# Three RMS norms moved behind their products, and the way back of the 128-slot experts in two fp32r products

**Trace summary.** How to read it: one execution, slowest core, us unless ns; L and a number is a source line. 1 busy time by engine, 2 the same in 40 slices (tenths; PEclk the granted TensorE clock), 3 DMA queues, 4 the chain that set the end, 5 groups by cost and what they waited for, 6 DMA issues and landing times.

```text
span 1238.6 us, 16228 instructions
## 1 busy us (share of the span) xinstructions
PE 1165.3 (94%) x6551; PEld 857.7 (69%) x6551; DVE 661.1 (53%) x722; ACT 557.6 (45%) x633; POOL 45.2 (4%) x92
## 2 busy tenths in 40 slices
PE   5989889999999999799998999999999989999986
PEld 5979768888879976687835848638658458486351
DVE  4866654445454432588705748318577058474053
ACT  3772453343344465467505637227356047264041
POOL 6010000000000022000000000000000000000000
PEclk8999999999998999999999999999999999999999
DMA  9622349555563522268889999899999899997993
GB/s 301 198 103 70 123 172 369 172 186 187 174 196 110 184 71 71 87 242 314 307 356 420 419 421 421 360 420 419 419 386 418 331 421 418 408 420 317 421 418 121
DMA packets 116928, 352.10 MB, mean 284 GB/s; under 512 B 8096, under 2 KB 55216, under 8 KB 116848
## 3 DMA queue, kind: packets, MB, share of 16 engines
q1 hardware_dynamic: 115552, 347.11, 72.9%
q0 software_dynamic: 1296, 3.90, 1.0%
HBM read 349.93 MB, written 1.05 MB: 283 GB/s over the span
## 4 chain that ended last, share of the span: by engine, by line
PE 84%; DMA 6%; DVE 5%; ACT 3%; issue 1%; SPq 0%; DVEq 0%; ACTq 0%
PE ps L551 20%; PE ps L552 19%; PE ps L553 19%; PE ps L1622 8%; PE ps L1643 6%; DMA arena_c<-in_o_moe_w_dram 4%; PE ps L1567 2%; PE ps L1604 2%; DVE all_lo L1793 2%; DMA arena_a<-in_o_moe_w_dram 1%; PE ps L1579 1%; PE ps L1284 1%; DVE u_act L2196 1%; DMA arena_a<-in_e_w_in_dram 1%; PE ps L1486 1%
## 5 line engine op out<-in xcount | busy, mean ns | idle before, releaser
L1793 DVE TENSOR_TENSOR all_lo<-arena_c,all_hi 128x1408 fp32r<-128x1408 f32 (+1 forms) x120 | 170.8, 1448 | 215.9 <-ACT all_hi L805 215.6
L805 ACT ACTIVATE all_hi<-arena_c 128x1408 fp32r<-128x1408 f32 (+1 forms) x120 | 146.4, 1246 | 244.0 <-DMA arena_c<-in_o_moe_w_dram 198.1
L1793 DVE TENSOR_TENSOR all_lo<-arena_a,all_hi 128x1408 fp32r<-128x1408 f32 (+1 forms) x96 | 138.4, 1471 | 23.6 <-ACT all_hi L805 23.2
L551 PE MATMUL ps<-all_hi,xg_hi 128*128 128x512 f32 (+1 forms) x384 | 145.2, 378 | 2.9 <-ACT u_act L1048 2.9
L552 PE MATMUL ps<-all_lo,xg_hi 128*128 128x512 f32 (+1 forms) x384 | 144.4, 376 | 0.0
L805 ACT ACTIVATE all_hi<-arena_a 128x1408 fp32r<-128x1408 f32 (+1 forms) x96 | 119.2, 1262 | 55.4 <-PE ps L553 35.2
L553 PE MATMUL ps<-all_hi,xg_lo 128*128 128x512 f32 (+1 forms) x384 | 143.7, 374 | 0.0
L551 PE MATMUL ps<-all_hi,x_hi 128*128 128x512 f32 (+1 forms) x336 | 126.1, 375 | 4.9 <-ACT xn L892 2.4
L1786 DVE TENSOR_TENSOR all_lo<-arena_a,all_hi 128x2048 fp32r<-128x2048 f32 x40 | 91.5, 2290 | 61.7 <-ACT all_hi L798 61.7
L552 PE MATMUL ps<-all_lo,x_hi 128*128 128x512 f32 (+1 forms) x336 | 122.6, 365 | 0.0
L553 PE MATMUL ps<-all_hi,x_lo 128*128 128x512 f32 (+1 forms) x336 | 122.5, 364 | 0.0
(11 more groups left out here) (357 smaller groups left out, 1768.2 us busy)
## 6 DMA issues: line engine op xcount, KB each, us to landing
arena_c<-in_o_moe_w_dram SPq DMA_DIRECT2D x136, 704.0 KB, 9.2
arena_a<-in_o_moe_w_dram SPq DMA_DIRECT2D x120, 704.0 KB, 9.0
arena_c<-in_o_moe_w_dram SPq DMA_DIRECT2D x45, 1024.0 KB, 14.7
arena_a<-in_o_moe_w_dram SPq DMA_DIRECT2D x35, 1024.0 KB, 15.7
arena_c<-in_e_ffn_w_dram SPq DMA_DIRECT2D x36, 512.0 KB, 4.9
arena_a<-in_e_ffn_w_dram SPq DMA_DIRECT2D x30, 512.0 KB, 5.0
arena_a<-in_e_w_in_dram SPq DMA_DIRECT2D x24, 512.0 KB, 9.3
arena_a<-in_o_w_qkv_dram SPq DMA_DIRECT2D x12, 512.0 KB, 4.4
```

The costliest lines, as they stand in the source:

```text
L551: pe.matmul(o, a_hi, b_hi, start=first, stop=False)
L805: act.activation(unit(all_hi, st), in_ring(WHERE[v][0] + off, st.size), ACT.Copy).then_inc(hi_done, 1)
L1793: tt(unit(all_lo, st), in_ring(WHERE[v][0] + off, st.size), unit(all_hi, st).bitcast(F32), ALU.subtract).then_inc(lo_done, 1)
```

**Starting point.**

| what | before |
|---|---|
| median of 3 runs | 1238.49 us |
| the profiled execution's own time | 1240.6 us |
| span of that execution | 1238.6 us |
| mean granted clock of TensorE | 0.984 |
| TensorE products busy | 1165.3 us (94%) |
| VectorE busy | 661.1 us (53%) |
| ScalarE busy | 557.6 us (45%) |
| ScalarE's rounding of a whole unit (128x2048) | 1.913 us mean |
| VectorE's normalising of one tile (128x1024) | 1.285 us mean |
| VectorE's copy of half an expert's results (128x512) | 0.691 us |
| ScalarE's copy of the other half | 0.597 us |

**Reference program.**

```python
h = x                                             # (1, 256, 1024) float32
h = h + even_mixer(rmsnorm(h, e_norm1), ...)      # gated MLP and DeltaNet heads, one output projection
h = h + swiglu(rmsnorm(h, e_norm2), w1, w3, w2)   # 1024 -> 2816 -> 1024
h = h + stick_breaking_mixer(rmsnorm(h, o_norm1), w_qkv, w_out)
h = h + moe_swiglu(rmsnorm(h, o_norm2), ...)      # 2 of 8 experts for each token, 1024 -> 2816 -> 1024 each
out = rmsnorm(h, final_norm)

def rmsnorm(x, g): return x * rsqrt(mean(x * x) + EPS) * g
# moe: logits = xn @ w_router; the two largest, their softmax as gates;
#      y = sum over experts e of gate[:, e] * swiglu(xn, w1[e], w3[e], w2[e])
```

**Patch.** Norms 1 and 2 (ahead of the dense feed-forward and of the attention's projection): TensorE transposes `h` itself, half a tile at a time as soon as it is added. The gain is a column for each transposed block, multiplied in while ScalarE and VectorE split eight blocks of 128x256 in place of four of 128x512. The inverse root is applied behind the product: as a scale of the SiLU and of the multiplication behind it, as a scale of the values, and as a row over the tokens (`rstd_row`, made by two small products) in the copies of the queries and keys, which go from ScalarE to VectorE. Norm 3: the router's product takes the transposed `h` and weights that hold the gain; the tokens' own normalising follows while the routing is worked out. The way back of a 128-slot expert: the float32 product becomes two fp32r products of a 0/1 matrix with the high and the low part of the results, and the gate is multiplied in where VectorE adds to `h`.

```diff
-            def norm(k, transposed=True, between=None):
+            def inverse_rms(k):
                 for t in range(TILES):
                     if k:
-                        act.wait_ge(h_ready, TILES * (k - 1) + t + 1)
+                        act.wait_ge(h_ready, 4 * (k - 1) + 2 * t + 2)
                     else:
                         act.wait_ge(ld_x[t], 16)
                     after(act.activation(xn[:, t, :], h[:, t, :], ACT.Square, accum_out=stat[:, k, t:t + 1]))
                     after(act.activation(stat[:, k, 2 + t:3 + t], stat[:, k, t:t + 1], ACT.Ln, scale=1.0 / D, bias=eps_col))
                     act.activation(stat[:, k, 4 + t:5 + t], stat[:, k, 2 + t:3 + t], ACT.Exp, scale=-0.5).then_inc(rinv_ready, 1)
-                if between is not None:
-                    between()
...
+                act.wait_ge(rinv_ready, TILES * (k + 1))
+            def x_evac(k):
+                if k in (1, 2):
+                    for s, c in enumerate(X_ORDER):
+                        act.wait_ge(xnT_done, 4 * k + c // 2 + 1)
+                        if s >= 2:
+                            act.wait_ge(xl_ready, x_count(k, X_ORDER[s - 2]))
+                        act.activation(x_hi[:, c, :], x_piece(k, c), ACT.Copy, scale=gain_of(k, c)).then_inc(xh_ready, 1)
+                    return
...
-            norm(1, between=lambda: split_hi(18))
+            x_evac(1)
+            split_hi(18)
+            inverse_rms(1)
...
-            norm(2, between=lambda: split_hi(A_QKV + SPLITS - 1))
+            x_evac(2)
+            split_hi(A_QKV + SPLITS - 1)
+            inverse_rms(2)
             for i in range(N_QK):
-                used(act, A_QKV + i)
-                src = ps[:, i % 4, :].rearrange("p (c n) -> p c n", c=2)
-                if i < 4:
-                    ins = act.activation(qT[:, 2 * i:2 * i + 2, :], src, ACT.Copy, scale=float(SB_D) ** -0.5)
-                else:
-                    ins = act.activation(kT[:, 2 * i - 8:2 * i - 6, :], src, ACT.Copy)
-                ins.then_inc(act_evac, 1)
                 split_hi(A_QKV + i + SPLITS)
...
-                    pe.wait_ge(xn_ready, TILES * k + t + 1)
-                    for b in range(4):
-                        for c in (2 * b, 2 * b + 1):
-                            at = (c % 2) * SEQ + t * P
-                            last = pe.transpose(ps[:, XT_BANKS[k][b], at:at + P], xn[:, t, c * P:(c + 1) * P], ident[:, :])
-                        if t == TILES - 1:
+                    if k == 0:
+                        pe.wait_ge(xn_ready, t + 1)
+                    for c in range(DC):
+                        if k and c % HC == 0:
+                            pe.wait_ge(h_ready, 4 * (k - 1) + 2 * t + c // HC + 1)
+                        src = h if k else xn
+                        last = pe.transpose(x_piece(k, c)[:, t * P:(t + 1) * P], src[:, t, c * P:(c + 1) * P], ident[:, :])
...
-                    pe.wait_ge(act_evac, 12 + i - 3)
+                    pe.wait_ge(qk_sb, i - 3)
                 project_T(A_QKV + i, i % 4, fresh=2 if i == 0 else None)
-            pe.wait_ge(act_evac, 12 + N_QK)
+                if i == 1:
+                    pe.wait_ge(rinv_ready, 3 * TILES)
+                    for t in range(TILES):
+                        last = mm(ps[:, 4, t * P:(t + 1) * P], stat[:, 2, 4 + t:5 + t].to_broadcast([P, P]), ident[:, :],
+                                  start=True, stop=True)
+                    last.then_inc(rstd_done, 1)
+            pe.wait_ge(qk_sb, N_QK)
...
                     if big(q):
-                        a, y = turn[:, t, :], y_exp[:, hf * 512:(hf + 1) * 512]
+                        for y, first in ((y_hi, True), (y_lo, False)):
+                            last = mm(ps[:, SCAT[q][m], :], turn[:, t, :], y[:, hf * 512:(hf + 1) * 512], start=first, stop=not first)
                     else:
                         rows = slice(hf * SMALL, (hf + 1) * SMALL)
-                        a, y = turn[rows, t, :], y_small[rows, :]
-                    mm(ps[:, SCAT[q][m], :], a, y, start=True, stop=True).then_inc(scat_done, 1)
+                        last = mm(ps[:, SCAT[q][m], :], turn[rows, t, :].bitcast(F32), y_small[rows, :], start=True, stop=True)
+                    last.then_inc(scat_done, 1)
...
-            def norm(k, last=False, between=None):
-                vec.wait_ge(ld_gain[k % 2], 16 * (k // 2 + 1))
-                for t in range(TILES):
-                    vec.wait_ge(rinv_ready, TILES * k + t + 1)
-                    stt(xn[:, t, :], h[:, t, :], stat[:, k, 4 + t:5 + t], gain[:, k % 2, :], ALU.mult, ALU.mult)\
-                        .then_inc(out_ready if last else xn_ready, 1)
-                if between is not None:
-                    between()
-                if not last:
-                    for b in range(4):
-                        vec.wait_ge(xh_ready, 4 * k + b + 1)
-                        cs = slice(2 * b, 2 * b + 2)
-                        tt(x_lo[:, cs, :], ps[:, XT_BANKS[k][b], :].rearrange("p (c n) -> p c n", c=2), x_hi[:, cs, :].bitcast(F32),
-                           ALU.subtract).then_inc(xl_ready, 1)
+            def normalise(k, t):
+                if t == 0:
+                    vec.wait_ge(ld_gain, {0: 16, 3: 32, 4: 48}[k])
+                vec.wait_ge(rinv_ready, TILES * k + t + 1)
+                stt(xn[:, t, :], h[:, t, :], stat[:, k, 4 + t:5 + t], gain[:, 0, :], ALU.mult, ALU.mult)\
+                    .then_inc(out_ready if k == 4 else xn_ready, 1)
+            def x_rest(k):
+                if k in (1, 2):
+                    for c in X_ORDER:
+                        vec.wait_ge(xh_ready, x_count(k, c))
+                        stt(x_lo[:, c, :], x_piece(k, c), gain_of(k, c), x_hi[:, c, :].bitcast(F32), ALU.mult, ALU.subtract)\
+                            .then_inc(xl_ready, 1)
+                    return
...
-            norm(1)
+            x_rest(1)
...
-            norm(2)
-            for i in range(A_QKV + SPLITS - 1, A_QKV + N_QK + SPLITS):
-                split_lo(i)
+            x_rest(2)
+            split_lo(A_QKV + SPLITS - 1)
+            split_lo(A_QKV + SPLITS)
+            vec.wait_ge(rstd_done, 1)
+            after(vec.tensor_copy(rstd_row, ps[:, 4, 0:SEQ]))
+            rstd_2 = rstd_row.unsqueeze(1).to_broadcast([P, 2, SEQ])
+            for i in range(N_QK):
+                used(vec, A_QKV + i)
+                src = ps[:, i % 4, :].rearrange("p (c n) -> p c n", c=2)
+                if i < 4:
+                    ins = stt(qT[:, 2 * i:2 * i + 2, :], src, float(SB_D) ** -0.5, rstd_2, ALU.mult, ALU.mult)
+                else:
+                    ins = tt(kT[:, 2 * i - 8:2 * i - 6, :], src, rstd_2, ALU.mult)
+                ins.then_inc(qk_sb, 1)
+                if i + 1 < N_QK:
+                    split_lo(A_QKV + i + 1 + SPLITS)
...
-            norm(3)
+            x_rest(3)
             vec.wait_ge(lgt_done, 1)
             vec.tensor_copy(logits_T, ps[0:NE, 0, 0:SEQ]).then_inc(lgT_ready, 1)
+            normalise(3, 0)
...
             vec.tensor_reduce(r_small[:, 0], r2[:, 4], AX.X, ALU.add).then_inc(r_d, 1)
+            normalise(3, 1)
...
-                    ins = vec.tensor_copy(y_exp[:, 0:512], ps[:, 6, :])
+                    for hf in range(2):
+                        cs = slice(hf * 512, (hf + 1) * 512)
+                        vec.wait_ge(y_act, y_count(q) - 1 + hf)
+                        tt(y_lo[:, cs], ps[:, 6 + hf, :], y_hi[:, cs].bitcast(F32), ALU.subtract).then_inc(y_vec, 1)
...
-                    tt(h[:, t, cs], h[:, t, cs], ps[:, SCAT[q][m], :], ALU.add).then_inc(scat_added, 1)
+                    stt(h[:, t, cs], ps[:, SCAT[q][m], :], tab[:, 4 + t, q:q + 1], h[:, t, cs], ALU.mult, ALU.add).then_inc(scat_added, 1)
```

More of the change, by code:

```diff
@@ L35, in trunk @@
     CONV_C = e_conv_w.shape[2] // P
+    N_ROWS = KCONV * CONV_C + 1
     CH = 64
@@ L277, in trunk, with gain_of @@
         iota = sb("iota", [P, P])
-        colt = sb("colt", [P, KCONV * CONV_C + 1])
+        colt = sb("colt", [P, N_ROWS + 3 * DC])
+        def gain_of(k, c):
+            return colt[:, N_ROWS + DC * (k - 1) + c:N_ROWS + DC * (k - 1) + c + 1]
         stat = sb("stat", [P, 5, 6])
@@ L348, in trunk @@
         kT = sb("kT", [P, DC, SEQ], stack=odd)
+        assert 2 * NZ + SEQ <= D
         sp_m = sb("sp_m", [P, 2, NZ], stack=odd)
@@ L373, in trunk @@
         hT_lo = sb("hT_lo", [P, 2, 2, SEQ], F32R)
+        dense_end = nc.sbuf_base
         def over(start):
@@ L394, in trunk @@
         sel_w = put("sel_w", [P, TILES, SLOTS])
-        back = put("back", [SLOTS, TILES, P])
+        back = put("back", [SLOTS, TILES, P], F32R)
         assert end[0] <= level_at + 4 * (LEVELS + 1) * P
-        y_exp = over(gain_at + 4 * D)[0]("y_exp", [SLOTS, D])
+        router_tmp = over(gain_at + 4 * D)[0]("router_tmp", [P, D])
+        y_hi = over(gain_at + 4 * D)[0]("y_hi", [SLOTS, D], F32R)
+        y_lo = over(gain_at)[0]("y_lo", [SLOTS, D], F32R)
```

(158 more changed lines are left out.)

61 lines of the change are left out of this document (31 added, 30 removed).

**Estimate beforehand.** TensorE was taken to bound the kernel where the change acts. Gains and losses of 6 + 4.4 - 3.7 + 2.5 + 4.5 = 13.7 us gave about 1224.5 us, range 1215 to 1233.

**Effect.** The kernel needs nearly the same time, 0.37% less.

The changed kernel takes 1235.13 us (12 runs, 1229.37 to 1238.91) against 1239.16 us for the kernel before beside it (12 runs, 1235.18 to 1240.96): ratio 0.9963, 95% interval 0.9946 to 0.998. It is faster by 4.0 us, where 14 were forecast. On another chip session the same kernel took 1234.56 us against 1240.19, ratio 0.9947 (0.9934 to 0.9959).

A forecast was written before the change was run, and what follows sets the result against it.

The forecast's parts named there:

- the last key copy: Attention's projection: behind a split in VectorE's queue, scores wait some 4.2 us longer; 3 us counted lost.
- the ways back: Expert products: 0.49 us saved for each of 16 parts, 7.8 less 1.2 for longer copies; 4.5 us counted.
- Norm 1: Ahead of the feed-forward: a 6.9 us gap keeps only the first block's split, about 0.8 us; 6 us gained.
- Norm 2: Ahead of the attention's projection: of a 5.1 us gap, 4.4 us are gained.
- Norm 3: Ahead of the routing: about 4.5 us gained, two normalisings of 1.285 us come back there; 2.5 us net.
- The rival of a VectorE queue that stalls all eight units: Attention's projection: each unit makes TensorE wait 4.2 us, 33.6 lost, about 1254 us; chance of slower 0.05.

**Why the prediction was wrong.**

The forecast was 13.7 us of gain, 1224.5 us; measured were 4.0 us, 1235.13. The main cause is the last key copy: it stood behind a low part that waits for the same unit, and that wait was counted as 3 us lost. Moving the copies of keys and queries ahead of those low parts, and nothing else, takes the changed kernel from 1234.56 to 1226.83 us, 7.7 us. The second term that failed is the ways back, 4.5 us counted, of which the traces leave about 2. What is left of the gain is hardly more than a side effect of the change: 24 more gain columns shift the tiles behind them by 96 bytes, and that alone makes the kernel before 3.6 us faster (ratio 0.9975, 0.9962 to 0.9988).

- **Norm 1, 6 us forecast, 4.4 measured.** The gap without a weight product falls from 7.0 to 2.6 us. I had read the additions to `h` as ended at 171.13 us; two more halves ran until 172.5. And behind the last half stand the transposes, one block's rounding (0.48 us) and its low part (0.49 us), more than the 0.8 us that I left.
- **Norm 2, 4.4 forecast, 4.24 measured** (6.80 to 2.56 us). The number is close by luck: I counted 5.1 us of gap where TensorE had 6.80, and left 0.7 where 2.56 stand. Splitting in eight blocks delivers two blocks in 1.09 us, and the queries' first products use one in 0.36 us, so TensorE waits for blocks at 364.60, 365.68 and 366.77 us. The eight units of queries and keys take 47.97 us as against 47.75, although they no longer begin at half clock.
- **The key copy, 3 us lost by forecast, 7.7 measured: the step that failed.** The wait itself came as forecast, 4.3 us (0.84 to 5.15). The step said that the scores' wait would partly be made up, since the splitting had to be done anyway. Nothing was made up. Behind the 5 us without a product the granted clock was 0.50 until 421 us, the score products took 1.65 us in place of 0.92, and the attention took 2.3 to 2.5 us more than the 85.33 us before, where with the copies moved it takes 85.83. The Trainium skill's "TensorE: Matmul & The Clock Gate", section "What's actually happening", has an idle array put to half rate; the trace agrees, with 0.50 behind this gap and 1.00 behind the 2.6 us gaps of norms 1 and 2 in the changed kernel. I had priced the idle time and not the clock behind it. Of the 7.7 us the trace shows 6.0 at this place; the rest is not told apart from the spread of the runs, whose mean granted clock was 0.9865 with the copies moved and 0.9842 without.
- **Norm 3, 2.5 forecast, 3.4 measured** (16.02 to 12.61 us from the last product to the gather). By its own terms, 4.5 less two normalisings of 1.285 us, the forecast was 1.9.
- **The ways back, 4.5 forecast, about 2 in the traces.** In the times nothing can be seen: with them undone alone the kernel took 1233.78 us against 1234.56. The products save a little less than counted: two parts went from 1.91 to 1.12 us, 0.40 for each where the forecast had 0.49. The first three of the four ways back do shorten the expert stage, by 4.4 us together. The fourth gains nothing, as the last expert's first step waits 1.3 us more for the results' second part, and the additions with a gate take 1.41 us for two where two plain ones took 1.29. Then come 2 us of idle time ahead of the last norm, which the forecast did not have. What makes them is open: they are there in every profiled kernel with the new ways back and in none with the old ones, and neither a shorter loop nor plain last additions took them away.
- **Not forecast: shorter products.** The feed-forward's first products start every 0.227 us in place of 0.234. From norm 1 to the feed-forward's end the changed kernel is 7.7 us shorter (199.06 to 191.37), of which the gap explains 4.4. The kernel before with its tiles shifted shows the same 0.227 us and 196.10 us for this stretch. The Trainium skill's "TensorE: Matmul & The Clock Gate", section "Back-to-back issue gap", gives about 216 ns for an isolated product of 512 columns and 131 ns for a sustained stream; neither is what the traces show for fp32r here, and the measurement decides.

In the second profiled execution of the changed kernel these stretches add up to 6.4 us less than in the trace before: 7.7 gained from norm 1 to the feed-forward's end, 4.2 at norm 2, 3.3 at norm 3, but only 0.2 in the experts; 6.6 lost at the key copy and behind it, 0.2 in the eight units, 2.2 at the end. In the experts the 4.4 us of the ways back are given back: their first 45 us ran at a granted clock of 0.90 in place of 0.96 and took 2.4 us more, and two later stretches took about 2 us more, for a reason that no run shows. Ahead of norm 1 the same execution is another 1.7 us longer. By the times the gain was 4.0 and 5.6 us in two sessions (their intervals reach from 2.5 to 8.2 us). The mean granted clock did not rise in the second session, 0.984 in 5 runs after and in 11 before, although the stretches of low clock at norms 1 and 2 are gone: others appear, at places that differ from one execution to the next. Why they fall where they do is open.

The rival of a VectorE queue that stalls all eight units did not come: it stalls the last one only, as units 4 to 7 use banks freed four units earlier.

**What to carry to other kernels.**

When a copy moves to another engine, look at what stands ahead of it in that engine's queue: a copy behind work that waits for the same product delays the next stage by that work's whole chain. Price a wait of TensorE with the clock behind it, which here added about 1.8 us to 4.2 in the trace. And before a small gain is put down to a change, take its tile layout alone to the chip: a shift of 96 bytes alone was measured at 3.6 us, the whole change at 4.0 and 5.6.

**What the runs showed of the hardware.**

fp32r products with 512 moving columns start every 0.234 or 0.227 us at the same granted clock of 1.00, by where the weights' tiles lie; the feed-forward's second products, whose two operands were shifted together, kept 0.233. Mostly 418 to 421 GB/s of weights arrived in the full slices of the expert stage without that shift of 96 bytes, and 411 to 414 in the seven traces with it. VectorE's jump over a loop that does not run cost 0.5 us in some kernels and 2.0 to 2.8 in others with nearly the same code. The 12 runs of the changed kernel differ by up to 9.5 us, and the longer ones have the lower mean granted clock (0.979 at 1238.91 us, 0.990 at 1229.37).
